# A transformer layer on eight cores: q from x times the scale alone, kept in fp32, with the shift's share of w_in added once the shift's slabs are there

## What was changed

The four scale slabs come first, then the shift's. A copy of x times the scale, xm, stands beside hT, and all eight heads of q are computed from xm and kept in fp32 (qraw) in place of bf16. The shift's slabs are read between the heads 5 to 7 of q, and hT is modulated then. The shift is held as two bf16 parts (b1sb); `shift_rows` multiplies it by the two q slabs of w_in, so these slabs hold their places until then, and DVE adds the result to q with the attention's scale and rounds to bf16 (qT). Six groups of k (four of the latent tokens, two of the state's rows) run over the first 12 channel blocks before the shift's last slab. The halo's x has a place of its own, xh, its transposes come in the first k slab after those q sums, and so do the four state rows of DVE. The cached keys are loaded after w_in's slab 1536 and transposed after k. kb16, the bf16 copy of k's rows, moves to 168 KB, into the place of VX, and the memset of VX's ones waits for k's last use of it; this wait stands on GpSimd, behind the slab (ada, 2, 1), ahead of the next slabs.

The diff, cut (ACT's and DVE's loops over k are regrouped in the same way, and ACT copies its share of q to qraw):

```diff
--- before.py
+++ after.py
@@ -167,10 +167,14 @@
         RING = 18 * KB
         junk = bf(66 * KB, 2048)
         tmp = [f32(70 * KB + i * 2 * KB, 512) for i in range(3)]
-        junkH = bf(180 * KB, 2048)
+        junkH = bf(108 * KB, 2048)
+        xh = [f32(196 * KB, D), f32(8 * KB, D)]
+        xm = bf(132 * KB, 16 * 1024).rearrange("p (k t) -> p k t", t=1024)
+        qraw = [f32((164 + 2 * i) * KB, 512) for i in range(16)]
+        b1sb = bf(206 * KB, 512).rearrange("p (k v) -> p k v", v=32)
         KCa = junk.rearrange("p (t f) -> p t f", f=1024)
         KCb = bf(70 * KB, 2048).rearrange("p (t f) -> p t f", f=1024)
-        kb16 = bf(70 * KB, 2048).rearrange("p (t f) -> p t f", f=512)
+        kb16 = bf(168 * KB, 2048).rearrange("p (t f) -> p t f", f=512)
         hT = bf(76 * KB, 16 * 1024).rearrange("p (k t) -> p k t", t=1024)
         hTH = bf(108 * KB, 16 * 256).rearrange("p (k t) -> p k t", t=256)
         pt = [bf(at, 512) for at in (108 * KB, 109 * KB, 128 * KB + 512, 129 * KB + 512)]
...
@@ -222,7 +226,7 @@
         def slab_in(c0):
             slab(("win", c0), (runs(w_in[c0 // 512]), 0, 16, 512))
 
-        ADA_FIRST = [(m, s) for s in range(4) for m in (1, 0)]
+        ADA_FIRST = [(m, s) for m in (1, 0) for s in range(4)]
         ADA_LATER = [(m, kq) for m in (2, 4, 3, 5) for kq in range(4)]
         ADA_NO = {ms: i for i, ms in enumerate(ADA_FIRST)}
...
@@ -232,15 +236,19 @@
         for ms in ADA_FIRST[:2]:
             slab_ada(*ms)
         slab_in(0)
-        for ms in ADA_FIRST[2:]:
+        for ms in ADA_FIRST[2:4]:
             slab_ada(*ms)
         slab_in(512)
+        for ms in ADA_FIRST[4:7]:
+            slab_ada(*ms)
         def slab_bias(*hs):
             for h in hs:
                 slab(("bias", h), (biasT_d[h], 0, 1, NBIAS))
 
         for c0 in range(1024, 3072, 512):
             slab_in(c0)
+            if c0 == 1024:
+                slab_ada(*ADA_FIRST[7])
             if c0 == 2560:
                 slab_bias(2)
...
@@ -297,10 +305,15 @@
                 tenant[o] = key
 
         ring = [18, 34, 50]
-        turn16 = 1
+        turn16 = 11
+        at_start = {("ada", 1, 0): 34, ("ada", 1, 1): 50, ("ada", 1, 2): 18, ("ada", 1, 3): 34, ("win", 512): 50,
+                    ("ada", 0, 0): 18, ("ada", 0, 1): 34, ("ada", 0, 2): 18, ("win", 1024): 34, ("ada", 0, 3): 18}
         for key, _ in SLABS:
             if key == ("win", 0):
                 put(key, 116, "win0")
+            elif key in at_start:
+                i = ring.index(at_start[key])
+                put(key, ring[i], f"ring{i}", ring[i])
             elif key[0] == "bias":
                 at = (124, 66, 70.5, 110)[key[1] % 4]
...
@@ -390,11 +406,9 @@
                     S.dma_start(out=xg[g][:, t, :], in_=xin[g * 512 + t * 128:g * 512 + (t + 1) * 128, :]).then_inc(
                         *tick(f"xg{g}{t}", "x", g, t, n=16))
 
-            sp.wait_ge("pe", "xT", 1, 15)
-            sp.wait_ge(PLACE[("ada", 0, 3)][1], "landed", ("ada", 0, 3))
+            sp.wait_ge(PLACE[("win", 1024)][1], "landed", ("win", 1024))
             for t in range(2):
-                S.dma_start(out=xg[1][:, t, :], in_=xin[1024 + t * 128:1152 + t * 128, :]).then_inc(
-                    *tick(f"xg1{t}", "x", 2, t, n=16))
+                S.dma_start(out=xh[t], in_=xin[1024 + t * 128:1152 + t * 128, :]).then_inc(*tick(f"xg1{t}", "x", 2, t, n=16))
             n = 0
             for c0 in range(1024, 3072, 512):
...
@@ -404,6 +418,7 @@
                         *tick(f"state{n % 3}", "out", n, n=16))
                     n += 1
                 if c0 == 1024:
+                    sp.wait_ge("pe", "xT", 2, 7)
                     S.dma_start(out=LNG, in_=lnv_d[0, :].partition_broadcast(128)).then_inc(*tick("lng", "in", n=16))
                     S.dma_start(out=BS_flat, in_=bs_d[0, :].partition_broadcast(128)).then_inc(*tick("bs", "in", n=16))
...
@@ -526,20 +542,21 @@
                         view = view.rearrange("p (r k) n -> p r (k n)", k=4)
                     G.dma_start(out=view, in_=src).then_inc(*tick(where, "part", key, i, n=16))
                 mark(where, "landed", key)
-                if key == ("win", 512):
+                if key == ("win", 1536):
 
                     ckv = ck_d.rearrange("(t p) f -> p t f", p=128)
                     pool.wait_ge("act", "xsq", 1, 3)
                     G.dma_start(out=KCa, in_=ckv[:, 0:2, :]).then_inc(*tick("kc_a", "in", n=16))
                     G.dma_start(out=KCb, in_=ckv[:, 2:4, :]).then_inc(*tick("kc_b", "in", n=16))
-                if key == QKV_ADA_KEY:
-
-                    pool.wait_ge("pe", "slab", ("win", 0))
+                if key == ("ada", 2, 1):
+
+                    pool.wait_ge("pe", "xT", 2, 7)
+                    pool.wait_ge("dve", "qf", 15)
                     for t in range(4):
                         G.dma_start(out=VC[:, t, :, 0:128], in_=cv_d[t * 128:(t + 1) * 128, :].rearrange("p (h d) -> p h d", d=128)).then_inc(
                             *tick("vc", "in", t, n=16))
                     mark("vc", "in")
-                    pool.wait_ge("pe", "xT", 2, 7)
+                    pool.wait_ge("pe", "k", 7, 0)
                     G.memset(zeros, 0.0)
                     G.memset(VC[:, :, :, 128:129], 1.0)
                     G.memset(VX[:, :, :, 128:129], 1.0).then_inc(*tick("pool", "ones"))
...
@@ -586,6 +603,18 @@
                                       start=(r == 0), stop=(r == 3))
                 mm.then_inc(*tick("pe", "ada", n))
                 slab_done(("ada", m, s))
+                small.append((n, sel))
+
+            def shift_rows(i, w):
+
+                n = 20 + i
+                ps = bank(0, "dve", "ada", n)
+                for r in range(4):
+                    for q in range(4):
+                        mm = T.matmul(ps[32 * q:32 * q + 32, :], lhsT=b1sb[:, 4 * q + r, :], rhs=w[:, 4 * q + r, :],
+                                      start=(r == 0), stop=(r == 3))
+                mm.then_inc(*tick("pe", "ada", n))
+                slab_done(("win", 512 * i))
                 small.append((n, sel))
 
             def ada_quarter(m, kq):
...
@@ pe_program @@
             def channels(s):
                 for k in range(4 * s, 4 * s + 4):
                     for (j, tb), ps in first.items():
-                        pe.wait_ge("dve", "mod", tb, k)
-                        mm = T.matmul(ps[:, :], lhsT=w[:, k, j * 128:(j + 1) * 128], rhs=hT[:, k, tb * 512:(tb + 1) * 512],
+                        pe.wait_ge("dve", "xm", tb, k)
+                        mm = T.matmul(ps[:, :], lhsT=w[:, k, j * 128:(j + 1) * 128], rhs=xm[:, k, tb * 512:(tb + 1) * 512],
                                       start=(k == 0), stop=(k == 15))
                         if k == 15:
                             mm.then_inc(*tick("pe", "q", j, tb))
 
             channels(0)
-            for s in range(1, 4):
-                for ms in ADA_FIRST[2 * s:2 * s + 2]:
-                    ada(*ms)
+            channels(1)
+            for s in (2, 3):
+                ada(1, s)
+                ada_small()
+                channels(s)
+
+            win0 = w
+            win512, = slab_in_use(("win", 512))
+            for h in range(3, NH):
+                w = (win0, win512)[h // 4]
+                j = h % 4
+                for tb in range(2):
+                    e = "dve" if tb == 0 else either()
+                    EV[("q", h, tb)] = e
+                    ps = bank(next_bank(b6), e, "q", h, tb)
+                    mm_group(ps[:, :], lambda k: w[:, k, j * 128:(j + 1) * 128],
+                             lambda k: xm[:, k, tb * 512:(tb + 1) * 512], 16, "q", h, tb)
                     ada_small()
-                channels(s)
-
-            for si, c0 in enumerate(range(0, 3072, 512)):
+                if h >= 5:
+                    ada(0, h - 5)
+            ada_small()
+
+            wk, = slab_in_use(("win", 1024))
+            k_first = {}
+            for j in range(4):
+                e = EV[("k", j, 1)] = either()
+                k_first[("k", j, 1)] = bank(next_bank(b6), e, "k", j, 1)
+            for t in range(2):
+                k_first[("kp", 0, t)] = bank(next_bank(b6), "dve", "kp", 0, t)
+
+            def k_channels(s):
+                for k in range(4 * s, 4 * s + 4):
+                    for (kind, a, b), ps in k_first.items():
+                        pe.wait_ge("dve", "mod", 1 if kind == "k" else 0, k)
+                        if kind == "k":
+                            lhs, rhs = wk[:, k, a * 128:(a + 1) * 128], hT[:, k, 512:1024]
+                        else:
+                            lhs, rhs = hT[:, k, b * 128:(b + 1) * 128], wk[:, k, :]
+                        mm = T.matmul(ps[:, :], lhsT=lhs, rhs=rhs, start=(k == 0), stop=(k == 15))
+                        if k == 15:
+                            mm.then_inc(*tick("pe", kind, a, b))
+
+            for s in range(3):
+                k_channels(s)
```

(231 more changed lines are left out.)

4 lines of the change are left out of this document (2 added, 2 removed).

## The program it belongs to

```python
D_MODEL, D_ATTN, N_HEADS_A, HEAD_DIM = 2048, 1024, 8, 128      # w_in: 2048 x 9216

def modulation(cvec, w_ada, b_ada):
    m = (jax.nn.silu(cvec) @ w_ada + b_ada)[..., None, :]
    return jnp.split(m, N_MOD, axis=-1)                        # shift, scale, gate, twice

def context_layer(x, mods, P):                                 # latent_layer: the same start
    sh1, sc1, g1, sh2, sc2, g2 = mods
    h = rms_norm(x, P['n_mix_pre']) * (1 + sc1) + sh1
    q, k, v, u, vb, ga, gb = in_projection(h, P)               # split(h @ w_in)
    y = merge_branches(context_attention(q, k, v), u, vb, ga, gb, P)
    x = x + g1 * rms_norm(y, P['n_mix_post'])
    return ffn_residual(x, sh2, sc2, g2, P), k, v              # k and v are outputs too
```

## The kernel as it stood

| | before |
|---|---|
| median of 3 runs | 1930.45 us (1929.34 to 1930.81) |
| the profiled execution | 1929.71 us, span of its slowest core 1928.7 us |
| spans of the eight cores | 1923.0 to 1928.7 us |
| mean granted TensorE clock | 0.974 to 0.976 of 2.4 GHz |
| PE busy | 1815.6 us (94%) |
| DVE, ACT, POOL busy | 411.2, 329.8, 121.7 us |
| q0, the queue of GpSimd's casting transfers | 181.15 MB, 68.0% of 16 engines' span |

### Profiler output for the unedited kernel

How to read it: one execution, slowest core, us unless ns; L and a number is a source line. 1 busy time by engine, 2 the same in 40 slices (tenths; PEclk the granted TensorE clock), 3 DMA queues, 4 the chain that set the end, 5 groups by cost and what they waited for, 6 DMA issues and landing times.

```text
span 1928.7 us, 22601 instructions; the slowest of 8 cores (1923.0 to 1928.7 us)
## 1 busy us (share of the span) xinstructions
PE 1815.6 (94%) x9236; PEld 867.5 (45%) x9236; DVE 411.2 (21%) x776; ACT 329.8 (17%) x667; POOL 121.7 (6%) x149
## 2 busy tenths in 40 slices
PE   2559999999999999997999999999999999999998
PEld 2324554654444444443554444444444444444443
DVE  2313210434152121223551111111111110001024
ACT  4101211753111111002451000000000000001010
POOL 1000000100000000000010000000000000000000
PEclk9669999999999999998999999999999999999999
DMA  9999797869898766985759877867677655656757
GB/s 237 173 171 190 127 167 131 142 101 143 136 160 132 128 109 110 149 160 119 204 122 120 81 64 80 82 76 74 75 83 77 64 69 83 91 76 105 109 116 261
DMA packets 157941, 236.21 MB, mean 122 GB/s; under 512 B 7888, under 2 KB 120592, under 8 KB 153232
## 3 DMA queue, kind: packets, MB, share of 16 engines
q0 software_dynamic: 146080, 181.15, 68.0%
q1 hardware_dynamic: 10608, 45.22, 7.5%
q10 hardware_dynamic: 1152, 8.39, 1.1%
HBM read 394.89 MB, written 21.00 MB: 216 GB/s over the span
## 4 chain that ended last, share of the span: by engine, by line
PE 87%; DMA 11%; issue 1%; DVE 0%; ACT 0%; SPq 0%; POOL 0%; DVEq 0%; ACTq 0%; POOLq 0%
PE bank L620 61%; PE bank L932 15%; DMA big<-w_ada 5%; PE bank L621 4%; DMA big<-w_in 3%; DMA big<-w_o 1%; PE bank L787 1%; DMA big<-xin 1%; PE bank L673 1%; PE bank L887 1%; DMA big<-w_down 1%; PE bank L598 1%; PE bank L766 0%; PE bank L768 0%; PE bank L613 0%
## 5 line engine op out<-in xcount | busy, mean ns | idle before, releaser
L620 PE MATMUL bank<-big 128*128 128x512 bf16 x5818 | 1313.5, 377 | 12.4 <-DMA big<-w_o 8.8
L620 PEld LDWEIGHTS bank<-big 128*128 128x128 bf16 x5818 | 567.8, 98 | 686.6 <-issue 23.3
L932 PE MATMUL bank<-big 128*128 128x512 bf16 x1408 | 304.2, 379 | 2.4 <-DVE big L1455 1.3
L932 PEld LDWEIGHTS bank<-big 128*128 128x128 bf16 x1408 | 137.6, 98 | 168.9 <-issue 3.3
L1455 DVE TENSOR_TENSOR big<-bank,big 128x512 bf16<-128x512 f32 x88 | 60.9, 692 | 535.5 <-PE bank L621 534.6
L621 PE MATMUL bank<-big 128*128 128x512 bf16 (+1 forms) x422 | 159.1, 377 | 0.0
L1114 ACT ACTIVATE big<-bank 128x512 f32<-128x512 f32 x88 | 52.5, 597 | 542.0 <-PE bank L621 542.0
L1069 ACT ACTIVATE big<-bank 128x512 bf16<-128x512 f32 x64 | 38.2, 597 | 288.6 <-PE bank L621 288.6
L1467 DVE TENSOR_TENSOR big<-bank,big 128x512 f32<-128x512 f32 x32 | 22.1, 691 | 239.7 <-ACT big L1121 230.8
L527 POOL DMA_DIRECT2D big<-w_gate x22 | 25.1, 1142 | 613.5 <-PE bank L621 572.6
L621 PEld LDWEIGHTS bank<-big 128*128 128x128 bf16 x422 | 41.3, 98 | 48.9
(11 more groups left out here) (144 smaller groups left out, 784.9 us busy)
## 6 DMA issues: line engine op xcount, KB each, us to landing
big<-w_ada POOLq DMA_DIRECT2D x24, 2048.0 KB, 18.0
big<-w_in POOLq DMA_DIRECT2D x18, 2048.0 KB, 33.9
big<-w_gate POOLq DMA_DIRECT2D x22, 1024.0 KB, 17.3
big<-w_up POOLq DMA_DIRECT2D x22, 1024.0 KB, 21.5
big<-w_down POOLq DMA_DIRECT2D x14, 1408.0 KB, 13.4
big<-xin SPq DMA_DIRECT2D x18, 1024.0 KB, 11.2
x1s<-big ACTq DMA_DIRECT2D x8, 1024.0 KB, 5.3
big<-x1s SPq DMA_DIRECT2D x8, 1024.0 KB, 12.1
```

The source lines that it names most:

```text
L620: T.matmul(ps, lhsT=lhs(k), rhs=rhs(k), start=(k == 0), stop=False)
L932: mm = T.matmul(ps[:, :], lhsT=actT[t // 4][:, k0 + k, (t % 4) * 128:(t % 4 + 1) * 128], rhs=w[:, k, :], start=(kk == 0 and k == 0), stop= ...
```

## Forecast, written ahead of the run

The prediction took the kernel as bound by slabs up to 143 us, with PE running without a gap later to k's end. Losing 17 us against 7 to 10 gained made it 7 to 10 slower: 1939 us, range 1927 to 1950.

## Timing with the edit

The kernel now needs 1.0% more time.

| | before | with the change |
|---|---|---|
| median | 1930.45 us | 1950.61 us |
| ratio, with its 95% interval | | 1.0103 (1.0090 to 1.0117) |
| the profiled execution | 1929.71 us | 1950.23 us |
| spans of the eight cores | 1923.0 to 1928.7 us | 1932.0 to 1949.2 us |

The change makes the kernel slower by 20 us, some 1%. In some executions one die runs at a lower clock and the time is longer; the medians here are over all executions, the ratios over those without it. The profiled execution in its page: the span, the busy line, and the costliest group of PE with the idle time before it.

The account below looks back on a forecast made before the run.

Parts of the forecast that it names:

- The main cause: GpSimd waits for the end of k before issuing the next bias and v's first slab; 17 us lost.
- the end of k: End of PE's k work, put at 258 to 262 us, 7 to 10 us earlier than 268.5.
- the second sum for the shift: After the shift's last slab: two sums of four rows of matmuls and k's last quarter end at about 190 us.
- the count of slabs: k needs eleven slabs, 12.2 us per 2.1 MB slab at 172 GB/s, the last at about 168 us.
- The waits themselves: Halo transposes wait for q's additions and halo's norm (about 4 us); fourth state copy for a store of some 10 us.
- the price of the wait: After k: about 19 us to load bias and v's first slab, then 35 of v; some 55 us, before 37.9.
- the clock may fall: PE's clock may fall in the new gaps; no size was given.

## Review

### Why the direction was right and the size wrong

**The main cause, which had been named.** The prediction said that GpSimd's wait for the end of k stands ahead of the load of v's first slab and costs 17 us. With the change that slab is issued at 266.4 us, behind the end of k, and not at 233.7, and PE stands still for 18.8 us. This wait alone is enough for the measured 20 us: added to the kernel before, it made it 1950.78 us, ratio 1.0106, against 1950.61 us and 1.0103 for the whole change. With the wait moved and the cached values' loads moved with it, and all else as changed, the kernel took 1930.52 us, ratio 0.9996. So the loss lies in the order of GpSimd's program; with that put right the rest of the change neither gains nor loses.

**The step that failed: the end of k.** The prediction put it at 258 to 262 us, 7 to 10 us earlier than 268.5, and counted that against the loss. Measured were 265.2 us on the core from which the prediction was read (core 7, the slowest before), 3.3 us earlier, and 261.1 to 269.5 on the eight cores, against 267.7 to 270.6 before. On core 4, the slowest with the change, k ended at 269.5, 0.8 us later than before. Of the 3.3 us, 2.3 are work that was moved and not work done sooner: the cached keys' transposes took 194.0 to 196.3 before, ahead of k, and now come behind it.

Two things had been mis-sized. The first lies ahead of the second sum for the shift, which was done at 193.5 and not at 190. The prediction had the last of eleven slabs at 168 us, and q and the first three quarters of the k groups done near 172; on core 7 it was 177.3 and 177.6. The first k slab could be issued only when PE was done with the shift's second slab, at 137.9, and landed at 158.9, so PE stood still for 9.5 us. The 72 matmuls behind it took 18.4 us, where at the full clock's 3.24 us for 15 they take 15.6. And the shift's last slab, issued at 148.2, landed at 177.3, with 2.1 MB of the halo's x beside it (landed at 177.0), which the count of slabs left out. No run takes these three apart.

The second is the clock behind each gap, for which the sum had no term. The waits themselves came about as said: 3.6 us for the halo's norm, 6.7 for the state copies behind a store of 9.3, and 1.3 more. But the granted clock fell in them. Busy time of core 7 in three stretches (the stretch and its length, then PE, PEld, DVE, ACT, POOL, granted PE clock, DMA share, GB/s):

```profile
160.00:170.00 10.00, 10.00 (x37) 4.04 (x36) 0.00 (x0) 0.00 (x0) 0.00 (x0) 0.77 1.02 228
...
210.00:220.00 10.00, 2.79 (x12) 2.42 (x12) 3.99 (x9) 1.95 (x4) 0.00 (x0) 0.66 1.04 202
...
240.00:250.00 10.00, 10.00 (x56) 5.28 (x54) 1.80 (x3) 1.76 (x3) 0.00 (x0) 1.00 1.03 203
```

The halo's 32 transposes took 6.7 us against 3.5 before, and the first group behind the second sum 4.31 against 3.24. On core 4 the lower clock reached into the halo's k groups as well: the first took 3.35 us, and 1.80 on core 7. That is part of why k ended 4 us later there.

**The second step, mis-sized: the price of the wait.** From the end of k to v's second half the prediction counted 19 us for the landing and 35 of v, some 55 in all. Measured on core 7 were 21.4 us to the landing, 0.2 to the start, 36.7 for ten groups of v and 1.0 for a w_ada slab, together 59.3 us, against 37.9 before. So the loss there was 21.4 us and not 17. Some 2.5 us more went into the landing: the sum had 15.7 us of pure transfer at 172 GB/s, and on seven of the eight cores the slab took 16.7 to 20.4 us from issue to landing, at 150 to 167 GB/s on core 7. Two went into the clock: it was said that the clock may fall, but no price was put on it. The same core after the end of k:

```profile
270.00:280.00 10.00, 0.00 (x0) 0.00 (x0) 0.00 (x0) 0.00 (x0) 0.45 (x1) 0.52 1.04 150
280.00:290.00 10.00, 3.15 (x8) 1.17 (x9) 0.00 (x0) 0.00 (x0) 0.00 (x0) 0.50 1.02 167
290.00:300.00 10.00, 10.00 (x45) 4.38 (x44) 1.38 (x2) 1.69 (x3) 0.00 (x0) 0.95 1.05 183
```

While PE waits, the granted clock is 0.50 to 0.52 of 2.4 GHz, which is the 1.2 GHz level; v starts at that level, its first group takes 5.42 us in place of 3.24, and by 290 to 300 the clock is back at 0.95. The Trainium skill, page "TensorE: Matmul & The Clock Gate", Part 1, says that the throttled state is the default and that activity releases it; the rows agree, with 0.50 to 0.52 during the wait and 0.95 after it.

**The third: which core the sum was for.** It was worked out on one core and then put on the slowest. On that one core v's second half starts 18.2 us late and the span grows by 1943.7 - 1928.7 = 15.0 us, on the others by 8.7 (core 3) to 24.8 (core 4). The metric goes from the slowest before, at 1928.7, to another slowest after, at 1949.2. Core 3, where k ended first, issued v's slab at 262.3 and had it 15.5 us later; core 4, where k ended last, issued it at 270.6 and had it 20.2 us later. The spread of the spans was 5.7 us before and 17.2 after, but the stall alone does not make it: it was 7.5 us with the wait alone in the kernel before, and 12.8 in the changed kernel with the wait and the cached values moved.

**What stood behind the wait.** Moving the wait alone gave back 11 of the 20 us: 1939.20 us, ratio 1.0045. That something stood behind it had not been foreseen in the prediction. The fp32 copy of q (qraw) lies where the cached values go, so their four loads, 1.0 MB, must come behind the last addition of q (done at 202), and in GpSimd's order the change puts them behind the w_ada slab of 229: they came at 230 and not at 163. There they stand ahead of v's slab, which then landed at 279. With them out of the way the rest of the loss went: from a ratio of 1.0045 to one of 0.9996 (1939.20 and 1930.52 us).

**Where the gain of the early q went.** It is small, and three waits in a row hid it: the state's copies behind three staging tiles, then k's second slab, which is issued behind a slab whose place a q slab holds (nothing is issued from 149 to 194 us), and then the loads ahead of v. A fourth staging tile alone, with the memsets moved, gave nothing (1939.15 against 1939.20 us): on the slowest core k's second slab landed at 227 and took the place of the wait, and where k did end 6 to 10 us earlier, PE waited 13 to 15 us for v's slab. With the fourth tile, the earlier k slab, and the memsets and cached values moved, the kernel took 1920.68 us, ratio 0.9947, 10 us faster than before the change. How the 10 us divide between the tile and the earlier slab was not measured. The wait of some 9 us for the first k slab is still in that kernel.

### What to carry to other kernels

A wait in the program of the engine that issues the loads is a wait for every load behind it. Before a tile is moved into another's place, follow who must now wait for it, and look at what that engine issues next; a memset of ones, which PE first needs at 365 us (core 7 with the change), some 100 us after k's end, held back the weights that were needed at once. Where slabs are loaded one step ahead and the transfers are busy, price also what is pushed into that step (here 1 MB of cached values), and price a stall with the landing time at the measured load, the slow clock after it, and the slowest core. Count every transfer that runs beside the slabs, not the slabs alone (here 2.1 MB of the halo's x).

### What the runs showed of the hardware

The same 2 MB slab of w_in behind the same bias took 15.5 us from issue to landing on the core that issued it first, and 18.5 to 20.4 us on the five cores that issued it 3.3 to 8.3 us later; two others took 16.7 and 17.9. Whether the cores share something there, no run here separates. The Trainium skill, page "DMA: Bandwidth & Descriptors", section Bandwidth, says that with both cores of an HBM domain streaming each gets about half the domain's bandwidth. No run here had one core alone, so this case neither bears that out nor speaks against it.

After waits of 10.9 to 20.8 us the first 15 matmuls of v took 5.4 to 6.2 us in place of 3.24 (5.42 on core 7 and 6.06 on core 3 with the change, 6.23 with the wait alone in the kernel before, 5.96 with the wait moved behind v's slabs). On core 7 the granted clock was 0.50 up to their start. Such a wait cost 2 to 3 us more than its length. Shorter ones had a price too: around waits of 3.6 and 6.7 us, 32 transposes took 6.7 us in place of 3.5.
